# A decoder layer on 8 cores: later order of softplus, and staggered tiles in two LayerNorm loops

## The chip, the cores and the metric

The program runs on the eight cores of one Trainium2 chip. Each core takes one batch element of 2048 tokens through the whole layer; the cores exchange nothing. The metric is the device time of the slowest core in microseconds (us). The profile shows one execution on that core. PE is TensorE (matmuls; PEld its weight loads), DVE is VectorE, ACT is ScalarE, POOL is GpSimd, SP is SyncE, which here only issues transfers.

## What is computed

The reference, cut to what matters for the change (D = 1024, 8 heads of 64, alpha = 2^(1/4)):

```python
proj = x @ w_in                      # pool | q | k | v | two gates
z = q @ k.T / 8                      # per head, causal, 128-query blocks
log_rem = where(causal, log_sigmoid(-z), 0)        # = -softplus(z)
later = reverse_cumsum(log_rem) - log_rem
a = where(causal, exp(log_sigmoid(z) + later), 0)  # stick-breaking weights
attn = a @ v
merged = sigmoid(gate_pool)*(pooled @ w_pu) + sigmoid(gate_attn)*(attn @ w_au)
x = layer_norm(alpha*x + merged @ w_o, ln1_g, ln1_b)
logits = x @ [w_rg | w_re]           # 4 groups, 32 experts
x = layer_norm(alpha*x + moe(x) + sigmoid(x @ w_pg)*(p @ w_pp), ln2_g, ln2_b)
```

## The kernel before

The kernel is written by hand in a list of operations. Each names its engine and the buffers that it reads and writes. Each engine runs its own operations strictly in the order of the list; before an operation it waits for the last writer of what it reads, and for the last writer and the readers of what it overwrites. So the order in the source is the order on every engine, and an operation that waits holds back everything behind it on its engine. There is no scheduler.

The stages follow each other: transposing x, projections, attention (D), gating (E), the first LayerNorm with the router's logits (F), routing, the gated extra input, 32 experts (H), the last LayerNorm with the output (J). Three of them matter here.

**Attention (D).** A unit is one head, one half of 1024 queries and one block of 128 keys; there are 192 units, and keys run from last to first. A unit on the diagonal has 128 to 1024 query columns (first the last key block, with 128 columns, then 256, and so on to 1024): 8 of 8 units in the first half of a head, and 8 of 16 in the second. The other 64 units have all 1024 columns. Three functions make a unit. `stage1` computes scores into `Zb` on PE (L411), then on ACT `Eb = exp(z)` (L414) and `SPb = ln(1 + Eb)` (L416, the softplus), and on the diagonal masks 128 columns of `SPb` on POOL (L419). `stage2` sums on PE into the single buffer `PBp`: a triangle times `SPb` (L432), ones times the running sum `Sb` (L435) and the scores once more (L437); ACT turns this into the weights `Ab = exp(-PBp)` (L443). On POOL it clears `Sb` at the first unit of a half (L430), clears the columns of `Ab` left of the diagonal, where there are any within the half of 512 (L442), and masks 128 columns of `Ab` (L446); DVE adds `SPb` to `Sb` (L449). `stage3` multiplies `Ab` by the values on PE (L460) and at the last key block copies the result out on DVE (L464). `Zb`, `Eb`, `SPb` and `Ab` have two buffers each, `PBp` and `Sb` one. The loop staggers the three functions over units:

```python
for it in range(nu + 2):
    if it < nu:
        stage1(units[it], it)
    if 0 <= it - 1 < nu:
        stage2(units[it - 1], it - 1)
    if 0 <= it - 2 < nu:
        stage3(units[it - 2], it - 2)
```

**First LayerNorm (F).** For each of 16 tiles of 128 tokens: SP loads x; PE multiplies with `w_o`, 16 matmuls into one of two buffers `Y` (L578); DVE adds alpha*x and sums the row into `rbuf` (L582); then the statistics in `ln_stats`: ACT squares and sums (L554), DVE makes the mean, its square and the variance (L556, L558, L560), ACT takes Ln and Exp for the inverse deviation (L562, L564), DVE the shift (L566). ACT normalises (L585), POOL multiplies by g and adds b (L587, L588), ACT writes alpha times this to `ACC` (L589). PE transposes the tile into the single buffer `psT` (L591); ACT copies each half to `XT` (L595), and after it DVE copies the same half for the router (L597, which lists `psT` as written and so waits for L595 of that half); PE multiplies with the router's weights (L600), and DVE adds the bias (L602). `rbuf`, `x1b` (the normalised tile) and `xr` (x) have two buffers each.

**Last LayerNorm (J).** For each of 16 tiles: DVE sums the row (L795), ACT squares and sums (L797) and puts the squares, which nobody needs, into the output buffer `ob`; DVE and ACT make the statistics (L799 to L809); ACT normalises into `ob` (L811), DVE multiplies by g (L813), POOL adds b (L814), SP stores the tile (L815). `ob` has two buffers, used in turn:

```python
P.add("act", lambda e, ...: e.activation(out=ob[b], in_=acc_i, func=AF.Square, accum_out=st[:, 1:2]),
      reads=[("ACC", i)], writes=[("ob", b), ("st2", i, 1)])
```

Of the kernel before, what the change touches and what calls it, by code (L numbers as in the profile page):

```python
# [8 lines left out]
AF = mybir.ActivationFunctionType  # L9
ALU = mybir.AluOpType  # L10
# [3 lines left out]
D = 1024  # L14
# [145 lines left out]
def build(dbg=False, upto=None):  # L160
# [29 lines left out]
    with ExitStack() as es:  # L190
# [213 lines left out]
        def stage1(u, ui):  # L404
# [5 lines left out]
            for (a, b) in pieces(c0):  # L410
# [4 lines left out]
                  reads=[("Z", zb)], writes=[("E", zb)])  # L415
            P.add("act", lambda e: e.activation(out=SPb[zb][:, c0:], in_=Eb[zb][:, c0:], func=AF.Ln, bias=1.0),  # L416
# [152 lines left out]
        for i in range(NT):  # L569
            b = i % 2  # L570
            yb = ps[:, b * 1024:(b + 1) * 1024]
            rbuf, x1b, x1Tf = rbufs[b], x1bs[b], x1Tfs[b]
            rk, xk, tk = ("rbuf", b), ("x1b", b), ("x1Tf", b)
            alias = ["wo_st"] if b == 1 else []
            P.add("sp", lambda e, i=i, b=b: e.dma_start(out=xr[b], in_=x_d[i * 128:(i + 1) * 128, :]), writes=[("xr", b)])
            for hh in range(2):
                for k in range(8):
                    P.add("pe", lambda e, i=i, hh=hh, k=k, yb=yb: e.matmul(yb[:, hh * 512:(hh + 1) * 512], lhsT=MG[:, k, i * 128:(i + 1) * 128],  # L578
                                                                         rhs=wo_bf[:, k, hh * 512:(hh + 1) * 512], start=(k == 0), stop=(k == 7)),
                          reads=["MG", "wo_bf"], writes=[("Y", b)])  # L580
            st = STT[:, i, :]
            P.add("dve", lambda e, b=b, yb=yb, st=st, rbuf=rbuf: e.scalar_tensor_tensor(out=rbuf, in0=xr[b], scalar=ALPHA, in1=yb, op0=ALU.mult, op1=ALU.add, accum_out=st[:, 0:1]),  # L582
                  reads=[("xr", b)], writes=[rk, ("st", i, 0), ("Y", b)] + alias)
            ln_stats(i, rbuf, rk, st, sqb, "sqb")
            P.add("act", lambda e, st=st, rbuf=rbuf, x1b=x1b: e.activation(out=x1b, in_=rbuf, func=AF.Identity, scale=st[:, 6:7], bias=st[:, 7:8]),  # L585
                  reads=[rk, ("st", i, 6), ("st", i, 7)], writes=[xk] + alias)
            P.add("pool", lambda e, x1b=x1b: e.tensor_tensor(out=x1b, in0=x1b, in1=g_bc, op=ALU.mult), reads=[xk, "g_bc"], writes=[xk])  # L587
# [203 lines left out]
        for i in range(NT):  # L791
# [73 lines left out]
```

How the kernel before makes its waits and increments, by code:

```python
        def run_engine(e, eng):  # L121
            for op in self.ops[e]:
                for (y, i) in plan[op]:
                    eng.wait_ge(semof(y, i), self.ops[y][i].semval)
                ins = op.fn(eng)
                if op.milestone:
                    if e == "sp":
                        ins.then_inc(sems["sp"][op.idx % K], 16)
                    else:
                        ins.then_inc(sems[e], 1)
            if e == "sp":
                n = len(self.ops["sp"])
                for i in range(max(0, n - K), n):
                    eng.wait_ge(sems["sp"][i % K], self.ops["sp"][i].semval)
```

## Time and profile before

| what | before |
|---|---|
| median of the runs | 4345.99 us (4344.64 to 4347.34, two runs) |
| the profiled execution, its own time | 4345.06 us |
| its span on the slowest core (the others 4333.3 to 4343.0) | 4343.5 us |
| stage D, from the first L414 to the barrier's end | 581.6 us |
| stage F, from the first L578 to the last L602 | 370.2 us |
| stage J, from the first L795 to the end | 109.0 us |

The span is the time from the first to the last instruction of the core; the execution's own time is 1.6 us longer, and all sums are made against it. Of every row the first number is the start, the second the duration. "Idle before" is how long the engine had nothing to do, with what ended that. Lines are those of the kernel before.

### The profile page before, as it was taken

What the parts mean: (1) busy time and instruction counts of PE and PEld (TensorE: products, weight loads), DVE (VectorE), ACT (ScalarE), POOL (GpSimd) and SP (SyncE); (2) the same over time, 40 slices, a digit from 0 to 9 for tenths busy, and PEclk for the clock granted to TensorE, in tenths of its full rate; (3) what the DMA queues carried; (4) which work ended last, traced back from release to release, by engine and by line L of the source; (5) the groups of instructions that cost most, each with busy time, mean ns of one, the idle gap of its engine ahead of it and who ended that gap; (6) DMA issues with size and microseconds to landing.
All of it is one profiled execution on the core that took longest, in us unless ns stands there. A gap on an engine that the chain in (4) does not pass through costs nothing.

```text
span 4343.5 us, 48622 instructions; the slowest of 8 cores (4333.3 to 4343.5 us)
## 1 busy us (share of the span) xinstructions
PE 3616.5 (83%) x16288; PEld 1659.7 (38%) x16288; DVE 1503.5 (35%) x2211; ACT 967.7 (22%) x1480; POOL 787.4 (18%) x710
## 2 busy tenths in 40 slices
PE   4676666496544489999999999999999999999990
PEld 3232222142332234444444444444444444444440
DVE  1421111121111224444444444444444444444445
ACT  1257767421222111111111111111111111111114
POOL 2213222232122241111111111111111111111103
PEclk9898989798656689999999999999999999999995
DMA  5000000211000241221221221221222122122001
GB/s 170 0 1 1 1 1 1 77 41 55 20 25 20 70 153 61 95 78 59 97 78 59 97 78 59 89 87 59 68 90 76 59 97 78 59 97 78 30 1 77
DMA packets 127362, 264.93 MB, mean 61 GB/s; under 512 B 5776, under 2 KB 8592, under 8 KB 127120
## 3 DMA queue, kind: packets, MB, share of 16 engines
q1 hardware_dynamic: 127120, 261.84, 18.0%
q8 instruction: 136, 2.23, 0.2%
q14 instruction: 106, 0.87, 0.1%
HBM read 253.43 MB, written 8.39 MB: 60 GB/s over the span
## 4 chain that ended last, share of the span: by engine, by line
PE 75%; ACT 9%; issue 5%; POOL 4%; DMA 3%; DVE 3%; ACTq 0%; POOLq 0%; DVEq 0%; SPq 0%
PE ps L751 41%; PE ps L767 20%; ACT arena L414 3%; PE ps L510 3%; ACT arena L416 2%; PE ps L578 2%; ACT arena L443 2%; PE ps L600 1%; PE ps L516 1%; PE ps L695 1%; PE ps L311 1%; POOL arena L587 1%; POOL arena L588 1%; DMA arena<-x 1%; DMA arena<-w_in 1%
## 5 line engine op out<-in xcount | busy, mean ns | idle before, releaser
L751 PE MATMUL ps<-arena 128*128 128x512 bf16 x8192 | 1793.3, 380 | 19.5 <-POOL arena L735 19.5
L751 PEld LDWEIGHTS ps<-arena 128*128 128x128 bf16 x8192 | 802.4, 98 | 989.9 <-issue 26.0
L767 PE MATMUL ps<-arena 128*128 128x512 bf16 x4096 | 904.8, 379 | 0.0
L755 DVE TENSOR_TENSOR arena<-ps,arena 128x512 bf16<-128x512 f32 x512 | 354.2, 692 | 1430.7 <-PE ps L751 1430.7
L754 ACT ACTIVATE arena<-ps 128x512 f32<-128x512 f32 x512 | 305.7, 597 | 2335.2 <-PE ps L751 2335.2
L770 DVE SCALAR_TENSOR_TENSOR arena<-ps,arena 128x512 f32<-128x512 f32 x1024 | 767.5, 751 | 123.9 <-PE ps L767 98.0
L735 POOL CAST arena<-arena 128x2048 bf16<-128x2048 f32 x192 | 361.8, 1893 | 2162.6 <-PE ps L751 1479.0
L767 PEld LDWEIGHTS ps<-arena 128*128 128x128 bf16 x4096 | 400.8, 98 | 483.2
L432 PE MATMUL ps<-arena 128*128 128x512 bf16 (+3 forms) x320 | 119.2, 373 | 194.4 <-ACT arena L443 192.0
L449 DVE TENSOR_TENSOR arena<-arena 128x1024 bf16<-128x1024 bf16 (+7 forms) x176 | 92.1, 523 | 469.8 <-PE ps L435 219.5
L443 ACT ACTIVATE arena<-ps 128x128 bf16<-128x128 f32 (+2 forms) x192 | 147.7, 769 | 128.3 <-POOL arena L442 100.8
L591 PE MATMUL ps<-arena 128*128 128x128 f32 x128 | 31.0, 424 | 166.5 <-POOL arena L588 166.5
L416 ACT ACTIVATE arena<-arena 128x128 bf16<-128x128 f32 (+2 forms) x192 | 155.1, 808 | 23.8 <-ACT arena L414 1.2
L414 ACT ACTIVATE arena<-ps 128x128 f32<-128x128 f32 (+2 forms) x192 | 147.6, 769 | 5.6 <-PE ps L411 5.3
L510 PE MATMUL ps<-arena 128*128 128x512 bf16 x512 | 119.3, 387 | 34.5 <-POOL arena L494 34.5
L432 PEld LDWEIGHTS ps<-arena 128*128 128x128 bf16 x320 | 31.3, 98 | 295.6 <-issue 284.8
L437 PE MATMUL ps<-arena 128*128 128x512 bf16 (+3 forms) x320 | 120.7, 377 | 0.0
L435 PE MATMUL ps<-arena 128*128 128x512 bf16 (+3 forms) x304 | 117.3, 386 | 0.0
L460 PE MATMUL ps<-arena 128*128 128x512 bf16 x320 | 111.1, 413 | 5.7 <-POOL arena L446 2.4
L578 PE MATMUL ps<-arena 128*128 128x512 bf16 x256 | 90.6, 532 | 29.9 <-POOL arena L550 29.9
L419 POOL TENSOR_TENSOR arena<-arena 128x128 bf16<-128x128 bf16 x128 | 55.8, 436 | 285.7 <-ACT arena L416 261.9
L411 PE MATMUL ps<-arena 128*128 128x512 bf16 (+3 forms) x320 | 101.3, 385 | 2.5 <-POOL arena L378 2.5
(136 smaller groups left out, 1712.5 us busy)
## 6 DMA issues: line engine op xcount, KB each, us to landing
arena<-w_eg SPq DMA_DIRECT2D x64, 1024.0 KB, 5.9
arena<-w_eu SPq DMA_DIRECT2D x64, 1024.0 KB, 6.9
arena<-w_ed SPq DMA_DIRECT2D x64, 1024.0 KB, 8.1
arena<-x SPq DMA_DIRECT2D x32, 512.0 KB, 3.7
arena<-w_in SPq DMA_DIRECT2D x8, 2048.0 KB, 11.0
out<-arena SPq DMA_DIRECT2D x16, 512.0 KB, 2.6
arena<-w_o SPq DMA_DIRECT2D x2, 2048.0 KB, 9.7
arena<-w_pg SPq DMA_DIRECT2D x2, 2048.0 KB, 7.9
```

What stands on the lines that cost most here:

```text
L414: P.add("act", lambda e: e.activation(out=Eb[zb][:, c0:], in_=Zb[zb][:, c0:], func=AF.Exp, scale=-1.0), reads=[("Z", zb)], writes=[("E", zb)])
L416: P.add("act", lambda e: e.activation(out=SPb[zb][:, c0:], in_=Eb[zb][:, c0:], func=AF.Ln, bias=1.0), reads=[("E", zb)], writes=[("SP", zb)])
L432: P.add("pe", lambda e, a=a, b=b: e.matmul(PBp[:, a:b], lhsT=triU, rhs=SPb[zb][:, a:b], start=True, stop=False), reads=[("SP", zb), "cbf"] ...
L443: P.add("act", lambda e: e.activation(out=Ab[zb][:, c0:], in_=PBp[:, c0:], func=AF.Exp, scale=-1.0), reads=["PB"], writes=[("A", zb)])
L510: P.add("pe", lambda e, k=k, bi=bi, slot=slot, pbs=pbs, cc=cc, tc=tc: e.matmul(bank(pbs + bi), lhsT=gw[slot][:, k, cc * 128:(cc + 1) * 128 ...
L578: P.add("pe", lambda e, i=i, hh=hh, k=k, yb=yb: e.matmul(yb[:, hh * 512:(hh + 1) * 512], lhsT=MG[:, k, i * 128:(i + 1) * 128], rhs=wo_bf[: ...
L735: P.add("pool", lambda e, sv=sv, dst=dst: e.tensor_copy(out=dst, in_=sv), reads=[("stg", s)], writes=[("slot", sk)])
L751: P.add("pe", lambda e, k=k, bk=bk, wv=wv, dc=dc, tc=tc: e.matmul(bank(bk), lhsT=wv[:, k, dc * 128:(dc + 1) * 128], rhs=XT[:, k, tc * 512: ...
L754: P.add("act", lambda e, q=q: e.activation(out=sgx[q], in_=bank(GB[q]), func=AF.Silu), reads=[("ps", GB[q])], writes=[("sgx", q)])
L755: P.add("dve", lambda e, q=q, hb=hb, dc=dc: e.tensor_tensor(out=hT[hb][:, dc, :], in0=bank(UB[q]), in1=sgx[q], op=ALU.mult), reads=[("ps", ...
L767: P.add("pe", lambda e, dc=dc, bk=bk, ti=ti, hh=hh, hb=hb, wd=wd: e.matmul(bank(bk), lhsT=hT[hb][:, dc, ti * 128:(ti + 1) * 128], rhs=wd[: ...
L770: P.add("dve", lambda e, bk=bk, i=i, hh=hh, e_=e_: e.scalar_tensor_tensor(out=ACC[:, i, hh * 512:(hh + 1) * 512], in0=bank(bk), scalar=CMB ...
```

## The change

Nothing is added to or taken from the computation, and no buffer is added; three loops issue their operations in another order. In D, the softplus and its mask leave `stage1` for a function `stage1b`, which the loop calls between `stage2` of the unit before and `stage3`. In F, a tile's work is cut in three (load, matmuls and residual; statistics, normalising and `ACC`; transposes, copies and logits), and the loop issues part a of tile n, part b of tile n-1 and part c of tile n-2. In J it is cut in two: sums and statistics of tile n are issued before normalising, scaling and storing of tile n-1.

```diff
                   reads=[("Z", zb)], writes=[("E", zb)])
+
+        def stage1b(u, ui):
...
             P.add("act", lambda e: e.activation(out=SPb[zb][:, c0:], in_=Eb[zb][:, c0:], func=AF.Ln, bias=1.0),
                   reads=[("E", zb)], writes=[("SP", zb)])
             if diag:
...
             if 0 <= it - 1 < nu:
                 stage2(units[it - 1], it - 1)
+            if it < nu:
+                stage1b(units[it], it)
             if 0 <= it - 2 < nu:
...
-        for i in range(NT):
+        def f_stage_a(i):   # load x, 16 matmuls into Y, residual add on DVE
...
+        def f_stage_b(i):
+            b, yb, rbuf, x1b, x1Tf, rk, xk, tk, alias, st = f_vars(i)
             ln_stats(i, rbuf, rk, st, sqb, "sqb")
...
+            P.add("pool", lambda e: e.tensor_tensor(out=x1b, in0=x1b, in1=b_bc, op=ALU.add), reads=[xk, "b_bc"], writes=[xk])
+            P.add("act", lambda e: e.mul(out=ACC[:, i, :], in_=x1b, mul=ALPHA), reads=[xk], writes=[("ACC", i)])
+
+        def f_stage_c(i):   # transposes, copies on ACT and DVE, logits, bias
...
+        for n in range(NT + 2):
+            if n < NT:
+                f_stage_a(n)
+            if 0 <= n - 1 < NT:
+                f_stage_b(n - 1)
+            if 0 <= n - 2 < NT:
+                f_stage_c(n - 2)
...
-        for i in range(NT):
+        def j_s1(i):        # L795 to L809: row sum, Square into ob[i % 2], statistics
...
+        def j_s2(i):        # L811 to L815: normalise, times g, plus b, store
...
+        for n in range(NT + 1):
+            if n < NT:
+                j_s1(n)
+            if n >= 1:
+                j_s2(n - 1)
```

Three places show the new order. First ACT in stage D, at the third and fourth unit of the first head. In the rows L414 is the Exp of the scores, L416 (after the change L422) the softplus, L443 (after: L449) the Exp that makes the weights. Before:

```order
L414 ACTIVATE arena<-ps 128x384
L416 ACTIVATE arena<-arena 128x384
L443 ACTIVATE arena<-ps 128x256
L414 ACTIVATE arena<-ps 128x512
L416 ACTIVATE arena<-arena 128x512
L443 ACTIVATE arena<-ps 128x384
```

and with the change:

```order
L414 ACTIVATE arena<-ps 128x384
L449 ACTIVATE arena<-ps 128x256
L422 ACTIVATE arena<-arena 128x384
L414 ACTIVATE arena<-ps 128x512
L449 ACTIVATE arena<-ps 128x384
L422 ACTIVATE arena<-arena 128x512
```

A unit's softplus now stands behind the weights' Exp of the unit before it; PE's order is what it was, and on POOL the clearing and masking of `Ab` of the unit before now stands ahead of the mask of `SPb`.

Second PE in stage F, from its first tile on. L578 (after: L587) is the matmul with `w_o`, L591 (L605) the transposes, L600 (L614) the router's logits. Before:

```order
L578 MATMUL ps<-arena 128x512 x16
L591 MATMUL ps<-arena 128x128 x8
L600 MATMUL ps<-arena 128x36 x8
L578 MATMUL ps<-arena 128x512 x16
L591 MATMUL ps<-arena 128x128 x8
L600 MATMUL ps<-arena 128x36 x8
```

and with the change:

```order
L587 MATMUL ps<-arena 128x512 x48
L605 MATMUL ps<-arena 128x128 x8
L614 MATMUL ps<-arena 128x36 x8
L587 MATMUL ps<-arena 128x512 x16
L605 MATMUL ps<-arena 128x128 x8
L614 MATMUL ps<-arena 128x36 x8
```

The first transposes now follow the matmuls of three tiles; after that the matmuls of tile n+1 follow the logits of tile n-2. On ACT, a pass is now Square, Ln, Exp, normalise and `ACC` of tile n-1, then both copies of tile n-2.

Third ACT in stage J, at the last tiles; L797 (after: L819) is the Square, L805 and L807 (L827, L829) Ln and Exp, L811 (L838) the normalising. The semaphores in brackets are what each waits for; s_dma is the store of the tile two before, which used the same `ob`. Before:

```order
L797 ACTIVATE arena<-arena 128x1024 [waits s_pool,s_dve,s_dma5]
L805 ACTIVATE arena<-arena 128x1 [waits s_dve]
L807 ACTIVATE arena<-arena 128x1 [waits s_act]
L811 ACTIVATE arena<-arena 128x1024 [waits s_act,s_dve]
L797 ACTIVATE arena<-arena 128x1024 [waits s_pool,s_dve,s_dma6]
```

and with the change:

```order
L819 ACTIVATE arena<-arena 128x1024 [waits s_pool,s_dve,s_dma5]
L827 ACTIVATE arena<-arena 128x1 [waits s_dve]
L829 ACTIVATE arena<-arena 128x1 [waits s_act]
L838 ACTIVATE arena<-arena 128x1024
L819 ACTIVATE arena<-arena 128x1024 [waits s_dve,s_pool,s_dma6]
```

The rows look alike, but L838 is now the normalising of the tile before the Square ahead of it, and it waits for nothing of its own any more.

## Rows read from the trace of the kernel before

**Rows 1.** The page: busy time of each engine, and the clock in 40 slices.

```profile
PE 3616.5 (83%) x16288; PEld 1659.7 (38%) x16288; DVE 1503.5 (35%) x2211; ACT 967.7 (22%) x1480; POOL 787.4 (18%) x710
PEclk9898989798656689999999999999999999999995
```

**Rows 2.** Busy time by stretch: D, F, J; then clock, DMA share, GB/s.

```profile
254.50:836.10 581.60, 381.55 (x1581) 153.47 (x1580) 109.78 (x191) 426.22 (x576) 148.68 (x368) 0.89 0.00 1
1071.20:1441.40 370.20, 176.34 (x640) 112.00 (x640) 55.04 (x144) 81.71 (x129) 74.80 (x32) 0.62 0.08 23
4234.50:4343.50 109.00, 0.00 (x0) 0.00 (x0) 60.84 (x113) 46.01 (x81) 37.58 (x16) 0.52 0.19 77
```

**Rows 3.** Timeline of one full unit in stage D: start, duration, engine, line.

```profile
824.14 1.01 ACT L414 ACTIVATE arena<-ps 128x1024 f32<-128x1024 f32 x1
824.39 0.38 PE L432 MATMUL ps<-arena 128*128 128x512 bf16 x1 [0.71 <-ACT arena L443]
...
825.30 1.06 ACT L416 ACTIVATE arena<-arena 128x1024 bf16<-128x1024 f32 x1
825.46 0.38 PE L437 MATMUL ps<-arena 128*128 128x512 bf16 x1
...
826.27 1.00 ACT L443 ACTIVATE arena<-ps 128x1024 bf16<-128x1024 f32 x1
827.17 1.01 ACT L414 ACTIVATE arena<-ps 128x1024 f32<-128x1024 f32 x1
```

**Rows 4.** Timeline of one diagonal block of eight units in D: ACT, then POOL.

```profile
542.71 1.02 ACT L443 ACTIVATE arena<-ps 128x1024 bf16<-128x1024 f32 x1 [1.07 <-PE ps L437]
...
546.42 0.28 ACT L443 ACTIVATE arena<-ps 128x128 bf16<-128x128 f32 x1 [1.90 <-POOL arena L442]
...
567.41 1.02 ACT L443 ACTIVATE arena<-ps 128x1024 bf16<-128x1024 f32 x1 [1.12 <-PE ps L437]
...
544.66 0.42 POOL L419 TENSOR_TENSOR arena<-arena 128x128 bf16<-128x128 bf16 x1 [2.45 <-PE ps L460]
...
545.91 0.42 POOL L442 MEMSET arena<- 128x384 bf16 x1
```

**Rows 5.** Busy time and clock of two stretches of D, on the diagonal.

```profile
549.00:552.00 3.00, 2.22 (x7) 0.95 (x8) 0.36 (x1) 1.99 (x5) 1.19 (x4) 0.50 0.00 0
585.00:588.00 3.00, 1.50 (x8) 0.84 (x9) 0.18 (x1) 2.36 (x3) 0.82 (x3) 1.00 0.00 0
```

**Rows 6.** Timeline of one pass of stage F.

```profile
1113.92 3.60 PE L600 MATMUL ps<-arena 128*128 128x36 f32 x16 [1.67 <-DVE arena L597]
...
1117.33 5.75 PE L578 MATMUL ps<-arena 128*128 128x512 bf16 x16
...
1123.25 1.22 DVE L582 SCALAR_TENSOR_TENSOR arena<-arena,ps 128x1024 f32<-128x1024 f32 x1 [5.43 <-PE ps L578]
...
1125.83 0.16 DVE L560 SCALAR_TENSOR_TENSOR arena<-arena 128x1 f32<-128x1 f32 x1 [0.82 <-ACT arena L554]
...
1133.23 1.06 ACT L589 ACTIVATE arena<-arena 128x1024 f32<-128x1024 f32 x1 [5.05 <-POOL arena L588]
...
1135.32 0.59 ACT L595 CAST arena<-ps 128x512 bf16<-128x512 f32 x1 [0.27 <-PE ps L591]
```

**Rows 7.** Timeline of one pass of stage J.

```profile
4313.73 1.06 ACT L797 ACTIVATE arena<-arena 128x1024 f32<-128x1024 f32 x1 [2.61 <-DVE arena L795]
...
4315.61 0.20 ACT L807 ACTIVATE arena<-arena 128x1 f32<-128x1 f32 x1
...
4316.17 1.24 ACT L811 ACTIVATE arena<-arena 128x1024 f32<-128x1024 f32 x1 [0.36 <-DVE arena L809]
4317.51 1.23 DVE L813 TENSOR_TENSOR arena<-arena 128x1024 f32<-128x1024 f32 x1 [1.44 <-ACT arena L811]
...
4318.88 2.35 POOL L814 TENSOR_TENSOR arena<-arena 128x1024 f32<-128x1024 f32 x1 [3.94 <-DVE arena L813]
```

**Rows 8.** The 16 stores of the output, from issue to landing.

```profile
DMA to landing us min/median/max: 2.6/2.6/3.6
```

More of the change, by code:

```diff
@@ L567, in ln_stats, with f_vars @@
                   reads=[("st", i, 2), ("st", i, 6)], writes=[("st", i, 7)])
-        for i in range(NT):
+        def f_vars(i):
             b = i % 2
[L571 to L575, printed above, removed]
+            return (b, ps[:, b * 1024:(b + 1) * 1024], rbufs[b], x1bs[b], x1Tfs[b], ("rbuf", b), ("x1b", b), ("x1Tf", b),
+                    (["wo_st"] if b == 1 else []), STT[:, i, :])
@@ L584, in build @@
             ln_stats(i, rbuf, rk, st, sqb, "sqb")
-            P.add("act", lambda e, st=st, rbuf=rbuf, x1b=x1b: e.activation(out=x1b, in_=rbuf, func=AF.Identity, scale=st[:, 6:7], bias=st[:, 7:8]),
+            P.add("act", lambda e: e.activation(out=x1b, in_=rbuf, func=AF.Identity, scale=st[:, 6:7], bias=st[:, 7:8]),
                   reads=[rk, ("st", i, 6), ("st", i, 7)], writes=[xk] + alias)
-            P.add("pool", lambda e, x1b=x1b: e.tensor_tensor(out=x1b, in0=x1b, in1=g_bc, op=ALU.mult), reads=[xk, "g_bc"], writes=[xk])
@@ L588, in build @@
-            P.add("pool", lambda e, x1b=x1b: e.tensor_tensor(out=x1b, in0=x1b, in1=b_bc, op=ALU.add), reads=[xk, "b_bc"], writes=[xk])
-            P.add("act", lambda e, i=i, x1b=x1b: e.mul(out=ACC[:, i, :], in_=x1b, mul=ALPHA), reads=[xk], writes=[("ACC", i)])
+            P.add("pool", lambda e: e.tensor_tensor(out=x1b, in0=x1b, in1=g_bc, op=ALU.mult), reads=[xk, "g_bc"], writes=[xk])
+            P.add("pool", lambda e: e.tensor_tensor(out=x1b, in0=x1b, in1=b_bc, op=ALU.add), reads=[xk, "b_bc"], writes=[xk])
@@ L806, in build @@
                   reads=[("st2", i, 4)], writes=[("st2", i, 5)])
[L807 removed]
+            P.add("act", lambda e: e.activation(out=st[:, 6:7], in_=st[:, 5:6], func=AF.Exp, scale=-0.5),
                   reads=[("st2", i, 5)], writes=[("st2", i, 6)])
[L809 removed]
+            P.add("dve", lambda e: e.scalar_tensor_tensor(out=st[:, 7:8], in0=st[:, 2:3], scalar=-1.0, in1=st[:, 6:7], op0=ALU.mult, op1=ALU.mult),
@@ L815, in build @@
-            P.add("sp", lambda e, i=i, b=b: e.dma_start(out=out_d[i * 128:(i + 1) * 128, :], in_=ob[b]), reads=[("ob", b)])
+        def j_s2(i):
+            b = i % 2
+            st = STT2[:, i, :]
+            acc_i = ACC[:, i, :]
+            P.add("act", lambda e: e.activation(out=ob[b], in_=acc_i, func=AF.Identity, scale=st[:, 6:7], bias=st[:, 7:8]),
+                  reads=[("ACC", i), ("st2", i, 6), ("st2", i, 7)], writes=[("ob", b)])
+            P.add("dve", lambda e: e.tensor_tensor(out=ob[b], in0=ob[b], in1=g_bc, op=ALU.mult), reads=[("ob", b), "g_bc"], writes=[("ob", b)])
+            P.add("pool", lambda e: e.tensor_tensor(out=ob[b], in0=ob[b], in1=b_bc, op=ALU.add), reads=[("ob", b), "b_bc"], writes=[("ob", b)])
+            P.add("sp", lambda e: e.dma_start(out=out_d[i * 128:(i + 1) * 128, :], in_=ob[b]), reads=[("ob", b)])
```

41 lines of the change are left out of this document (21 added, 20 removed).

## The prediction

> **What bounds the kernel now.** I read the page first: PE is busy for 83% of the span, and its clock is full in the last 23 of 40 slices, most of which are the experts [rows 1]. The change doesn't touch that stage. What it touches is D, F and J, which take 582, 370 and 109 us [rows 2], so these are read by their own waits, on the timeline.
>
> In D, ACT is busy for 426 of 582 us [rows 2]. A full unit shows the pattern: Exp of the scores, softplus, weights' Exp, and 3.03 us from one L414 to the next [rows 3]. ACT never idles there. PE starts its sums 0.15 us after the weights' Exp of the unit before has ended (826.27 - 3.03 + 1.00 = 824.24, against 824.39), and the last of the six ends at 825.84 [rows 3]; the reader is to see that all this lies beside ACT's next two instructions. On the diagonal ACT does wait: 1.90 us for the clearing L442, which stands on POOL behind the mask L419, which waits for the softplus of the next unit [rows 4].
>
> In F a pass is one chain through four engines, with almost nothing beside it: 370 us for 16 tiles, 23.1 each, with PE's clock at 0.62 [rows 2]. J is a chain of DVE and ACT; POOL's add, the store and its landing lie beside the next tile [rows 7, 8].
>
> **D, full units (64).** Before, the sums had their softplus a whole weights' Exp ahead. Now ACT runs the weights' Exp, then the softplus, and only then can PE sum, and the next weights' Exp needs those sums. The loop is: softplus 1.06; 0.15 to PE; six matmuls, 825.46 + 0.38 - 824.39 = 1.45; 0.09 to ACT (an estimate, from POOL's clearing, 545.91 + 0.42, to 546.42 [rows 4]); weights' Exp 0.90 until ACT can issue the next (827.17 - 826.27) [rows 3]. That is 3.65 us. The Exp of the next scores, 1.01, lies under the 1.69 of PE's part and costs nothing. 0.62 more, times 64: **+40 us**.
>
> **D, diagonal units (128, in 16 blocks of 8).** One block took 567.41 - 542.71 = 24.70 us [rows 4]. With the change POOL clears and masks `Ab` ahead of the softplus's mask, so most waits for L442 go; in their place softplus, mask, sums and weights' Exp are serial. For a unit of 256 to 1024 columns: the weights' Exp of the unit before until the next issue, 0.18 to 0.82 (durations of 0.28 to 1.02 by width [rows 4], less the overlap of 0.10); the softplus, 0.04 longer than an Exp of its width [rows 3]; the mask 0.42 with 0.15 on either side and 0.09 before ACT, 0.81; three matmuls over all columns, at full clock 0.21 per 512 columns, and 0.17 at the end. Over seven units: 3.5 + 5.2 + 5.7 + 6.8 = 21.2. The first unit still waits for both clearings on POOL: 0.90 for the Exp before, 0.32 softplus, 0.15, from the mask's start to the clearing's end 545.91 + 0.42 - 544.66 = 1.67 [rows 4], 0.09: 3.1. Together 24.3, which is -0.4 a block, **-6 us**, if the clock is full.
>
> It isn't always: one stretch on the diagonal ran at 0.50, another at 1.00 [rows 5], and D's mean is 0.89 [rows 2], so about a fifth of D ran at the lower level. Before, slow matmuls lay largely beside ACT or POOL; now they are on the chain. At the lower level a unit's three sums cost w x 3/2400 us more: 0.48 at 384 columns, 0.64 at 512, 1.12 at 896. If about the same share stays slow, that is 2.4 us a block (these three and part of 640): **+38 us**. Bounds: 0 with a full clock, and 5.3 a block, +84, with every unit from 384 columns on at the lower level. I take 38, as PE's share in D falls, which is no reason for a better clock, while the stretch at 585 held the full clock with PE busy for 0.50, less than the new full units will have (ten matmuls of 0.21 in 3.65, 0.58) [rows 5]. D in all: **+72**, between +34 and +118.
>
> A row speaks against so high a price: an ACT instruction that depends on nothing starts 0.10 before the end of the one ahead (827.17 against 826.27 + 1.00), while the softplus started 0.15 after the Exp on which it depends [rows 3]. The new order puts an independent instruction between the two. The Trainium skill (ScalarE: Activation LUTs, section What ACT_TABLE_LOAD costs) has such an overlap too: back-to-back ACTIVATEs overlap by about 93 ns. By that rule alone D would get faster, which is rival (a); the trace agrees with its size.
>
> **F.** The parts are staggered, but the engines' queues tie them. On PE pass n is matmuls(n), transposes(n-2), logits(n-2). Logits(n-2) wait for the copies on DVE, these for those on ACT (the `psT` key), which stand on ACT behind the `ACC` write of tile n-1. That waits for POOL's two operations, these for the normalising, this for DVE's statistics of n-1, and those stand on DVE behind the residual add of tile n, which waits for matmuls(n). Matmuls(n+1) stand behind logits(n-2). So a pass stays one chain. What leaves it: the Square (from the add to L560 took 1125.83 - 1123.25 = 2.58; the add with its sum, 1.3, and two small DVE operations will take 1.85), and the transposes (from L589 to the second copy took 1135.32 - 1133.23 = 2.09; the `ACC` write, 0.97, and one copy, 0.6, will take 1.57) [rows 6]. That is 1.2 a pass: 22.9 (1135.32 + 1.5 - 1113.92, where 1.5 is DVE's copy and the step to PE) becomes 21.7.
>
> Of the 18 passes 13 are whole. The head: second add at 8.6 us (two tiles of matmuls), L560 at 10.4, a function table's load 1.3, to the `ACC` write 7.4 (1133.23 - 1125.83), then 0.97, Square 1.3 and 7.4 for tile 1, then 1.57 + 1.5: logits at 32. The tail from the logits of tile 13: 4.4 to L560, 7.4, 1.57 + 1.5, logits 3.6, transposes and copies 3.6, logits and bias 3.9: 26. 32 + 13 x 21.7 + 26 = 340 against 370: **-30 us**. Matmuls to add took 5.9 [rows 6]; it is 3.6 at full clock (16 of 0.21 and 0.2) and 7.0 at the lower level, which over 13 passes moves the term to between -60 and -15. The loads of x keep their place on SP and have most of a pass to land.
>
> **J.** Now the Square of tile n+1 stands on ACT right behind the normalising of tile n-1, and it writes the `ob` that tile n-1's store reads. Before, a whole tile lay between store and Square. The chain is now: Square to Exp 1.88; Exp to normalising 0.29 (an estimate, from Ln to Exp, 0.20 and a step); 1.34 to DVE; 1.37 to POOL; POOL 2.35 [rows 7]; 0.07 to SP and 0.15 back to ACT (estimates from the steps above); landing 2.6 [rows 8]. That is 10.05 a tile, where 16 tiles took 109.0 [rows 2], 6.4 apart. The first such wait is at tile 2, 16.4 us into J (two Squares, then the chain); 13 passes, 130.7; then two normalisings, POOL twice and the last store, 12.5. 159.6 - 109.0 = **+51 us**; with the longest landing, 3.6, +64; with half of the landing hidden, +34. DVE's sum of the next tile lies under POOL's add.
>
> **Sum.** 72 - 30 + 51 = +93. The profiled execution's 4345.1 + 93 = **4438 us**; it lies 0.9 under the median, so that is +2.1%.
>
> **Rivals.** (a) ACT stays the bound in D and the dependence goes: 0.25 x 192 = -48, with -30 and +51 it is 4318, on the other side. For it: ACT never idles on full units. Against: PE's part would have to be under the Exp that covers it, 1.01 instead of 1.69 [rows 3]; from there on it decides.
>
> (b) F overlaps as the loop is written. ACT's own pass is then the bound: Square 1.3, 7.4 to the `ACC` write, 0.97, two copies 1.2, 10.9 us [rows 6]; 18 x 10.9 = 196, -174, and 4345 + 72 - 174 + 51 = 4294. It needs logits free of the `ACC` write ahead; keys and order rule that out, unless I misread them.
>
> (c) D's clock is full throughout: 34 - 30 + 51 gives 4400. For it: the stretch at 585; against it, the one at 549 [rows 5].
>
> (d) The full units fall to the lower level too: 64 x 1.28 = +82 more, 4520. PE's 0.58 against 0.50 at full clock speaks against it [rows 5].
>
> (e) The stores hardly hold J, and it is left with DVE's 60.8 us [rows 2], -48: 72 - 30 - 48, 4339. The wait on the store's semaphore in the order speaks against it.
>
> **How the numbers follow.** The forecast has 0.72, (c) 0.10, (d) 0.08, (a) 0.02, (b) 0.04, (e) 0.04. A measurement here tells about 2%, 87 us, from no change. The forecast's terms spread by some 30 us about +93, so 0.58 of its chance, 0.42, lies above 87; with (d) slower has 0.50. Faster by 2% would be under 4259, below every case: 0.02 for what I don't see. Within 2%: 0.48. The range of 4385 to 4495 is D at +45, F at -45, J at +40, and D at +105, F at -15, J at +60. It holds (c) and leaves out (a), (b), (e), half of (d) and the ends of the forecast, 0.2.
>
> **What would show it.** In D, on full units, ACT idles some 0.7 us ahead of each weights' Exp, released by PE; units are 3.65 apart; the waits for L442 are gone but for the first unit of a half. In F a pass is 21.7 us, and DVE's statistics start right after an add. In J the Square starts after a store's landing, 10 us after the one before, and J takes 160. The prediction is wrong if full units stay near 3.0 apart, F's passes are near 11, or J's under 8.

## The result and the profile after

The ratio of after to before is **1.0273 [1.0259, 1.0287]**: slower by 2.7%. The profiled execution took 4463.4 us with a span of 4461.9 on the slowest core (the others 4447.8 to 4460.5), against 4345.1 and 4343.5 before: +118. Some executions of any of these kernels have one die at a lower clock; the comparisons leave them out, and of the last kernel below, whose profiled execution was one of them, only the stages are read from the profile.

First the page of the changed kernel, its first part and the clock in 40 slices.

```profile
PE 3647.5 (82%) x16288; PEld 1664.1 (37%) x16288; DVE 1501.4 (34%) x2211; ACT 950.1 (21%) x1480; POOL 785.2 (18%) x710
PEclk8887778789766589999999999999999999999985
```

Against [rows 1] no engine has more work but PE, +31 us, and PE's instructions are the same 16288; they took longer. The digits say where: slices 3 to 7 had 8 and 9 and now have 7 and 8, and those are stage D. Slices 16 to 38, most of them the experts, stand as they were.

Busy time by stretch of the changed kernel: D, F, J, in the columns of [rows 2].

```profile
251.50:940.30 688.80, 433.89 (x1583) 168.30 (x1582) 111.04 (x192) 413.73 (x576) 145.78 (x369) 0.79 0.00 1
1171.00:1511.60 340.60, 157.10 (x640) 102.67 (x640) 54.35 (x144) 78.43 (x129) 74.80 (x32) 0.65 0.08 25
4304.40:4461.90 157.50, 0.00 (x0) 0.00 (x0) 59.68 (x113) 44.25 (x81) 38.29 (x16) 0.51 0.13 53
```

D is measured here up to the start of the barrier's own clearing, which by the same measure is 583.9 us before. (The 581.6 of the table further up ends with the last weights' Exp, at 836.1, and not with the barrier; the clearing starts at 838.4.) So the +118 is D +104.9, F -29.6, J +48.5, and -5.4 in what lies between. ACT's work in D even shrank, 426 to 414, but its share of the stretch fell from 0.73 to 0.60: it no longer bounds D.

What it waits for is in the groups of instructions, the weights' Exp, before and then after (busy time, mean, then idle time before it and what ended that).

```profile
L443 ACT ACTIVATE arena<-ps 128x128 bf16<-128x128 f32 (+2 forms) x192 | 147.7, 769 | 128.3 <-POOL arena L442 100.8 <-PE ps L437 21.8 <-PE ps L411 4.4
```

```profile
L449 ACT ACTIVATE arena<-ps 128x128 bf16<-128x128 f32 (+2 forms) x192 | 148.8, 775 | 271.1 <-PE ps L443 243.0 <-POOL arena L448 26.3 <-PE ps L466 1.9
```

The change does take away the wait for the clearing on POOL, 100.8 to 26.3. It puts 243.0 us of waiting for the sums in its place, where 21.8 were.

**A full unit in D.** The timeline of the changed kernel, ACT's and PE's rows, answering to [rows 3].

```profile
665.91 1.02 ACT L449 ACTIVATE arena<-ps 128x1024 bf16<-128x1024 f32 x1 [0.78 <-PE ps L443]
666.83 1.05 ACT L422 ACTIVATE arena<-arena 128x1024 bf16<-128x1024 f32 x1
667.78 1.02 ACT L414 ACTIVATE arena<-ps 128x1024 f32<-128x1024 f32 x1
...
668.02 0.38 PE L438 MATMUL ps<-arena 128*128 128x512 bf16 x1 [1.35 <-ACT arena L422]
...
669.10 0.38 PE L443 MATMUL ps<-arena 128*128 128x512 bf16 x1
...
669.58 1.02 ACT L449 ACTIVATE arena<-ps 128x1024 bf16<-128x1024 f32 x1 [0.78 <-PE ps L443]
```

The loop closes: weights' Exp, softplus, 0.14 later the first sum, the last sum ends at 669.48, 0.10 later the next weights' Exp. It is 3.67 from one to the next. Over the eight units of a head they are 29.3 to 29.8 us, against 23.8 before in the mean, 0.71 a unit.

**The diagonal.** The timeline of the changed kernel at the last units of a block (ACT, POOL, PE): first the sums of the unit with 768 columns, then the unit with 1024 columns. Below it are three stretches of 3 us with busy time and clock, as in [rows 5].

```profile
639.76 0.37 PE L438 MATMUL ps<-arena 128*128 128x256 bf16 x1 [1.17 <-POOL arena L448]
...
641.21 0.63 PE L443 MATMUL ps<-arena 128*128 128x512 bf16 x1
...
641.94 0.81 ACT L449 ACTIVATE arena<-ps 128x768 bf16<-128x768 f32 x1 [2.18 <-PE ps L443]
...
646.96 0.92 ACT L449 ACTIVATE arena<-ps 128x896 bf16<-128x896 f32 x1 [2.29 <-PE ps L443]
647.78 1.05 ACT L422 ACTIVATE arena<-arena 128x1024 bf16<-128x1024 f32 x1
...
648.97 0.42 POOL L425 TENSOR_TENSOR arena<-arena 128x128 bf16<-128x128 bf16 x1 [0.52 <-ACT arena L422]
...
649.65 0.38 PE L438 MATMUL ps<-arena 128*128 128x512 bf16 x1 [1.19 <-POOL arena L425]
...
651.20 1.02 ACT L449 ACTIVATE arena<-ps 128x1024 bf16<-128x1024 f32 x1 [1.46 <-PE ps L443]
```

```profile
611.00:614.00 3.00, 2.84 (x9) 1.32 (x10) 0.56 (x1) 0.72 (x2) 0.07 (x1) 0.50 0.00 0
614.00:617.00 3.00, 1.80 (x10) 0.74 (x9) 0.00 (x0) 1.90 (x3) 0.99 (x3) 0.98 0.00 0
...
638.00:641.00 3.00, 1.83 (x7) 0.77 (x6) 0.00 (x0) 1.76 (x3) 1.10 (x3) 0.50 0.01 3
```

Softplus, mask, sums and weights' Exp follow each other, as in the prediction. In the last unit the step from the mask's end (649.39) to PE's start is 0.26, not 0.15; over all units on the diagonal it is 0.20 in the mean. The sums of the unit with 768 columns take 2.08 us (639.76 to 641.84), and those of the unit with 1024 columns only 1.45 (649.65 to 651.10): the first ran at 0.50, PE's lower level of 1.2 GHz, the second at the full clock. In these two blocks, from 599 to 647, PE stood at 0.50 in 13 of 16 such stretches, and within them it rose only behind the busiest, 611 to 614. The second of them has the lowest clock of all blocks, 0.55; in the mean of the 16 blocks it is 0.68, against 0.84 before. On the full units it is 1.00 before, and 1.00 after but for one of the eight heads, 0.95. A block of eight units takes 28.1 us in the mean of 16 (27.3 to 29.4), against 24.4 before (23.7 to 25.3).

**A pass of F.** The timeline of the changed kernel, from one residual add to the next, answering to [rows 6].

```profile
1299.27 1.22 DVE L590 SCALAR_TENSOR_TENSOR arena<-arena,ps 128x1024 f32<-128x1024 f32 x1 [4.58 <-PE ps L587]
...
1302.04 1.24 ACT L596 ACTIVATE arena<-arena 128x1024 f32<-128x1024 f32 x1 [0.36 <-DVE arena L574]
...
1308.34 1.06 ACT L600 ACTIVATE arena<-arena 128x1024 f32<-128x1024 f32 x1 [5.05 <-POOL arena L599]
1309.30 1.24 ACT L609 CAST arena<-ps 128x512 bf16<-128x512 f32 x2
...
1310.43 1.06 ACT L562 ACTIVATE arena<-arena 128x1024 bf16<-128x1024 f32 x1
...
1311.60 3.60 PE L614 MATMUL ps<-arena 128*128 128x36 f32 x16 [11.63 <-DVE arena L611]
...
1315.00 6.42 PE L587 MATMUL ps<-arena 128*128 128x512 bf16 x16
...
1321.60 1.22 DVE L590 SCALAR_TENSOR_TENSOR arena<-arena,ps 128x1024 f32<-128x1024 f32 x1 [6.10 <-PE ps L587]
```

The `ACC` write L600 waits 5.05 for POOL, and behind it on ACT stand the copies L609 of another tile, whose `psT` had long been ready. PE waits 11.63 us for them. The Square L562, which the prediction took off the chain, runs beside DVE's copies. The last twelve passes are 21.67 us in the mean, against 23.10 before.

**A pass of J.** The timeline of the changed kernel, answering to [rows 7], and from the view of the stores who waited for them (us, times) and their landing [rows 8].

```profile
4350.07 1.06 ACT L819 ACTIVATE arena<-arena 128x1024 f32<-128x1024 f32 x1 [6.66 <-DMA out<-arena]
...
4351.94 0.20 ACT L829 ACTIVATE arena<-arena 128x1 f32<-128x1 f32 x1
4352.05 1.23 ACT L838 ACTIVATE arena<-arena 128x1024 f32<-128x1024 f32 x1
...
4353.38 1.23 DVE L840 TENSOR_TENSOR arena<-arena 128x1024 f32<-128x1024 f32 x1 [0.97 <-ACT arena L838]
...
4354.75 2.34 POOL L841 TENSOR_TENSOR arena<-arena 128x1024 f32<-128x1024 f32 x1 [7.52 <-DVE arena L840]
...
4356.10 1.00 DVE L823 TENSOR_TENSOR arena<-arena 128x1 f32<-128x1 f32 x1
4357.16 10.21 SPq L842 DMA_DIRECT2D out<-arena  x2
4359.95 1.06 ACT L819 ACTIVATE arena<-arena 128x1024 f32<-128x1024 f32 x1 [6.67 <-DMA out<-arena]
```

```profile
ACT arena L819: 93.5, 14
...
DMA to landing us min/median/max: 2.6/2.7/2.8
```

The store is issued at 4357.16, and 2.79 later the Square starts that had waited for its landing. A tile takes 9.88 us, of which ACT idles 6.66; 14 of 16 Squares wait so.

### The profile page after: what moved, and what is told of

It reads as the page before. It is cut to its first block, busy times and chain, and to the rows that moved or that the text cites. A ratio compares the mean times of both kernels' runs of the same rounds, so it can differ in the third digit from the quotient of the medians.

```text
span 4461.9 us, 48467 instructions; the slowest of 8 cores (4447.8 to 4461.9 us)
## 1 busy us (share of the span) xinstructions
PE 3647.5 (82%) x16288; PEld 1664.1 (37%) x16288; DVE 1501.4 (34%) x2211; ACT 950.1 (21%) x1480; POOL 785.2 (18%) x710
## 4 chain that ended last, share of the span: by engine, by line
PE 78%; ACT 6%; POOL 5%; issue 4%; DMA 4%; DVE 2%; POOLq 0%; ACTq 0%; SPq 0%; DVEq 0%
PE ps L773 40%; PE ps L789 20%; ACT arena L422 3%; PE ps L518 2%; PE ps L438 2%; PE ps L587 2%; PE ps L441 2%; PE ps L443 2%; PE ps L614 1%; PE ps L717 1%; PE ps L524 1%; PE ps L311 1%; DMA out<-arena 1%; POOL arena L598 1%; POOL arena L599 1%
## 5 line engine op out<-in xcount | busy, mean ns | idle before, releaser
L773 PEld LDWEIGHTS ps<-arena 128*128 128x128 bf16 x8192 | 802.2, 98 | 990.2 <-issue 26.2
L438 PE MATMUL ps<-arena 128*128 128x512 bf16 (+3 forms) x320 | 128.9, 403 | 252.5 <-ACT arena L422 89.0
L449 ACT ACTIVATE arena<-ps 128x128 bf16<-128x128 f32 (+2 forms) x192 | 148.8, 775 | 271.1 <-PE ps L443 243.0
L614 PE MATMUL ps<-arena 128*128 128x36 f32 x256 | 57.6, 407 | 175.9 <-DVE arena L611 175.9
L422 ACT ACTIVATE arena<-arena 128x128 bf16<-128x128 f32 (+2 forms) x192 | 153.3, 799 | 0.1
L414 ACT ACTIVATE arena<-ps 128x128 f32<-128x128 f32 (+2 forms) x192 | 147.6, 769 | 3.4 <-PE ps L411 2.5
L443 PE MATMUL ps<-arena 128*128 128x512 bf16 (+3 forms) x320 | 133.4, 417 | 0.0
L441 PE MATMUL ps<-arena 128*128 128x512 bf16 (+3 forms) x304 | 128.6, 423 | 0.0
L614 PEld LDWEIGHTS ps<-arena 128*128 128x128 f32 x256 | 55.8, 330 | 179.8 <-issue 179.8
L411 PE MATMUL ps<-arena 128*128 128x512 bf16 (+3 forms) x320 | 118.0, 443 | 2.0 <-POOL arena L378 2.0
L587 PE MATMUL ps<-arena 128*128 128x512 bf16 x256 | 85.2, 509 | 29.6 <-POOL arena L558 29.6
```

The source lines that it names most:

```text
L438: P.add("pe", lambda e, a=a, b=b: e.matmul(PBp[:, a:b], lhsT=triU, rhs=SPb[zb][:, a:b], start=True, stop=False), reads=[("SP", zb), "cbf"] ...
L441: P.add("pe", lambda e, a=a, b=b: e.matmul(PBp[:, a:b], lhsT=ones_bf, rhs=Sb[:, a:b], start=False, stop=False), reads=["S", "cbf"], writes ...
L443: P.add("pe", lambda e, a=a, b=b: e.matmul(PBp[:, a:b], lhsT=NKTp[:, h, kb * 128:(kb + 1) * 128], rhs=QT[:, m, hf * 1024 + a: hf * 1024 + ...
L587: P.add("pe", lambda e, hh=hh, k=k: e.matmul(yb[:, hh * 512:(hh + 1) * 512], lhsT=MG[:, k, i * 128:(i + 1) * 128], rhs=wo_bf[:, k, hh * 51 ...
L773: P.add("pe", lambda e, k=k, bk=bk, wv=wv, dc=dc, tc=tc: e.matmul(bank(bk), lhsT=wv[:, k, dc * 128:(dc + 1) * 128], rhs=XT[:, k, tc * 512: ...
```

## The experiments

All are edits of the kernel before unless they say otherwise. The stages, in us, each from its own profiled execution, with the ratio to the kernel before and its 95% interval where there is one:

| kernel | D (clock) | F | J | span | ratio |
|---|---|---|---|---|---|
| before | 583.9 (0.89) | 370.2 | 109.0 | 4343.5 | |
| after | 688.8 (0.79) | 340.6 | 157.5 | 4461.9 | 1.0273 [1.0259, 1.0287] |
| d_only | 685.3 (0.82) | 372.6 | 108.5 | 4442.1 | 1.0236 [1.0211, 1.0261] |
| f_only | 584.9 | 340.3 | 108.7 | 4308.7 | 0.9918 [0.9878, 0.9958] |
| j_only | 584.3 | 372.7 | 157.0 | 4388.4 | 1.0109 [1.0085, 1.0134] |
| j_scratch | 685.6 (0.81) | 340.9 | 102.3 | 4405.7 | 1.0152 [1.0128, 1.0177] |
| d_mask_late | 604.2 (0.81) | 372.9 | 108.7 | 4358.5 | 1.0060 [1.0026, 1.0094] |
| d_clear_early | 483.0 (0.98) | 372.0 | 108.6 | 4241.9 | 0.9748 [0.9651, 0.9845] |
| d_fill | 657.6 (0.92) | 370.2 | 108.3 | 4413.9 | one run, 4415.5 |
| f_acc_late | 584.4 (0.90) | 249.8 | 108.6 | 4219.7 | one run, 4221.2 |
| j_skew | 581.3 (0.91) | 370.8 | 85.7 | 4316.5 | two runs, 4318.0 and 4322.8 |
| best | 482.7 (0.98) | 246.8 | 85.4 | | 0.9432 [0.9413, 0.9450] |

### One part of the change alone

d_only, f_only and j_only each take one loop of the change:

```diff
 # d_only
+            if it < nu:
+                stage1b(units[it], it)      # softplus and its mask, behind stage2
 # f_only
-        for i in range(NT):
+        for n in range(NT + 2):             # f_stage_a(n), f_stage_b(n - 1), f_stage_c(n - 2)
 # j_only
-        for i in range(NT):
+        for n in range(NT + 1):             # j_s1(n), j_s2(n - 1)
```

> The kernel before with the new order in D alone. If the three loops are independent, as the sum in the prediction takes them, the time is 4345 + 105 = 4450, since D went from 583.9 to 688.8 us in the trace of the change; F stays 370 and J 109. Rival: the loss is not D's own but a clock that all stages share; then D alone loses clearly less than 105.

> The kernel before with the new order in F alone. Independent loops: 4345 - 30 = 4315, F at 341 us with passes of 21.7. Rival (the tiles overlap and something else in the changed kernel held F back): F near 200, time near 4170.

> The kernel before with the new order in J alone. Independent loops: 4345 + 48 = 4393, J at 157 us with some 10 us from Square to Square, each ended by a store's landing.

D alone costs +101 in its stage, F alone gains 29.9, J alone costs 48.0: together +119, where the three stages of the whole change moved by +124. Their profiled executions, 4443.7, 4310.3 and 4390.0, differ from 4345.1 by +99, -35 and +45, together +109 of the +118. (The other runs lie close, but for two of f_only's eight, 4321.6 and 4348.2.) So the three parts hardly touch each other. Rivals (a) to a faster D, (b) to an F of 200 us and (e) to an unharmed J are out.

### J: is it the store?

j_scratch is the changed kernel with two buffers of its own for the squares that nobody needs. The squares are written elsewhere; besides that, the first two tiles also wait for the last user of that memory (the "+ ...").

```diff
+        jsq = [R(46, 4), R(50, 4)]
-            P.add("act", ... out=ob[b], in_=acc_i, func=AF.Square, ...), writes=[("ob", b), ("st2", i, 1)])
+            P.add("act", ... out=jsq[b], in_=acc_i, func=AF.Square, ...), writes=[("jsq", b), ("st2", i, 1)] + ...)
```

> The changed kernel, all three loops, but the Square of J writes its squares, which nobody reads, to two buffers of its own instead of the output buffers. If the store's landing is what makes J long, J falls from 157 to about 102 us: its pass is then normalising to DVE 1.34, times g 1.15, row sum 1.24, Square to Exp 1.88, Exp to normalising 0.3, 5.9 us, little under the 6.4 of before; time 4463 - 55 = 4408. Rival: the staggered order itself (POOL's adds holding up DVE, or ACT's order) makes J long; then J stays above 140 and the time near 4450.

The timeline of this kernel, the Squares of two tiles in a row:

```profile
4344.73 1.06 ACT L820 ACTIVATE arena<-arena 128x1024 f32<-128x1024 f32 x1 [2.56 <-DVE arena L818]
...
4350.67 1.06 ACT L820 ACTIVATE arena<-arena 128x1024 f32<-128x1024 f32 x1 [2.56 <-DVE arena L818]
```

They wait for DVE's row sum, not for a store, and stand 5.94 apart instead of 9.88. J falls from 157.5 to 102.3, so the write into `ob` is the whole of J's loss, and the staggering by itself is worth 6.6 us against before.

### D: the order on ACT, the mask, and the clock

d_mask_late leaves the softplus where it was and moves only its mask behind `stage2`: POOL's new order without ACT's.

```diff
-            if diag:                       # in stage1
+        def stage1b(u, ui):                # called between stage2 and stage3
+            if diag:
                 P.add("pool", ... out=SPb[zb][:, c0:c0 + 128], ... in1=mask01, op=ALU.mult)
```

> Stage D alone; the softplus is back in its early place on ACT, and only its mask on POOL stays where the change puts it, behind clearing and mask of the unit before. If the late softplus is what costs, full units go back to 3.0 us and D loses at least the 45 us of these; diagonal blocks go from 28.0 to some 25 (two masks of 0.42 are still in a row between weights' Exp and sums). D about 600 to 615, time near 4370. Rival: the order on POOL is what costs; then D stays near 689.

The group of the weights' Exp in this kernel:

```profile
L449 ACT ACTIVATE arena<-ps 128x128 bf16<-128x128 f32 (+2 forms) x192 | 147.3, 767 | 108.4 <-PE ps L443 93.4 <-POOL arena L448 12.0 <-PE ps L411 1.6
```

The wait for POOL's clearing is gone here too, 12.0, and the wait for PE is 93.4 instead of 243.0. D is +20, so of the +101 of d_only about 81 belong to the softplus behind the weights' Exp and 20 to POOL's new order. The clock of D is 0.81 here and 0.82 in d_only, so a low clock by itself doesn't make D long by 100 us. What differs is how much of the sums ACT has to wait for.

d_fill is d_only with the scores' matmuls issued twice on diagonal units (the second writes the same again), so that PE has more to do there.

```diff
+            for rep_ in range(2 if diag else 1):
                 for (a, b) in pieces(c0):
                     P.add("pe", ... e.matmul(Zb[zb][:, a:b], ...)
```

> Stage D alone with the change's order, but on the diagonal the score matmuls are issued twice, into the same place, while PE waits for the softplus: more work, none of it on the chain if the clock is full. If the low clock makes part of the loss, the clock over D rises from 0.79 to 0.9 or more, diagonal blocks go from 28.0 toward the 25.2 of full clock, and D from 689 to about 650. Rival: the clock adds nothing, the chain is bound by its steps; then D stays at 689 or gets longer.

The window of D in this kernel:

```profile
253.30:910.90 657.60, 404.28 (x1738) 173.42 (x1772) 110.98 (x192) 413.57 (x576) 145.89 (x368) 0.92 0.00 1
```

With 192 more matmuls PE is busy no longer than in d_only (404 against 416 us; some 36 records are missing here, which is under 10 us), with a clock of 0.92 instead of 0.82, and D is 27.7 us shorter. A diagonal block takes 26.2 us instead of 27.9; the full units are as they were. The sums of the units with 640 and 768 columns, which take 1.78 and 2.08 in the changed kernel at 0.50, take about 1.0 and 1.2 here at 1.00. It is one run; the step in D is far above what other kernels with the same D differ by (685.3, 685.6, 688.8).

d_clear_early goes the other way. It leaves the softplus in `stage1` and issues the two clearings of a unit ahead of the next unit's `stage1`, and so ahead of its mask on POOL: it aims at the wait of [rows 4] alone.

```diff
+        def stage0(u, ui):
+            if kb == 8 * hf + 7:
+                P.add("pool", lambda e: e.memset(Sb, 0.0), writes=["S"])       # was in stage2
+            if c0 > c0b:
+                P.add("pool", lambda e: e.memset(Ab[zb][:, c0b:c0], 0.0), ...)  # was in stage2
         for it in range(nu + 2):
+            if 0 <= it - 1 < nu:
+                stage0(units[it - 1], it - 1)
             if it < nu:
                 stage1(units[it], it)
```

> Stage D alone, the order of the kernel before, but the clearing of the weights' and the running sum's buffers goes on POOL ahead of the softplus's mask instead of behind it. If the wait for that clearing, 100.8 us of ACT's idle time in the kernel before, is the wait that sets the diagonal blocks, D falls by most of it, to 480 to 510, time near 4255. Rival: behind it lies PE or the mask of the next unit, and D falls by under 30.

The timeline of ACT in this kernel over one diagonal block, its start, the first weights' Exp and its end; then the group of the weights' Exp and the window of D:

```profile
554.32 1.02 ACT L438 ACTIVATE arena<-ps 128x1024 bf16<-128x1024 f32 x1 [1.13 <-PE ps L435]
...
556.04 0.26 ACT L438 ACTIVATE arena<-ps 128x128 bf16<-128x128 f32 x1
...
571.41 1.02 ACT L438 ACTIVATE arena<-ps 128x1024 bf16<-128x1024 f32 x1 [1.13 <-PE ps L435]
```

```profile
L438 ACT ACTIVATE arena<-ps 128x128 bf16<-128x128 f32 (+2 forms) x192 | 146.0, 760 | 29.1 <-PE ps L435 18.7 <-POOL arena L470 10.4
...
254.20:737.20 483.00, 347.68 (x1582) 145.58 (x1582) 111.19 (x192) 417.60 (x576) 146.05 (x369) 0.98 0.00 1
```

The block shown takes 17.1 us and is the shortest; in the mean of 16 a block takes 18.1 where it took 24.4, and sixteen times 6.3 make the 101 us by which D is shorter. ACT's idle time ahead of the weights' Exp fell from 128.3 to 29.1 us, of which the wait for the clearing fell from 100.8 to 10.4: nearly all of the gain is that wait. The clock of D rose too, from 0.89 to 0.98; what that adds by itself, no run separates.

### F: what holds a pass

f_acc_late is f_only with one ACT operation issued later: the `ACC` write of tile n-1 comes behind the copies of tile n-2.

```diff
         for n in range(NT + 2):            # f_stage_a(n), f_stage_b(n - 1), f_stage_c(n - 2), then
-            P.add("act", ... e.mul(out=ACC[:, i, :], in_=x1b, mul=ALPHA) ...)   # in f_stage_b
+            if 0 <= n - 1 < NT:
+                f_acc(n - 1)                                                   # the same, behind f_stage_c
```

> Stage F alone with the change's order, but the write of a tile's ACC goes on ACT behind the copies of the tile before it, so that these no longer wait for POOL. If that place is what ties the passes, a pass goes from 21.7 to about 16 (matmuls to add 5.9, to statistics 1.85, to normalising 1.1, its 1.25, two copies 1.2, 1.5, logits 3.3) and F from 341 to about 255, time near 4230. Rival: PE's order (logits ahead of the next matmuls) binds by itself and passes stay above 20.

The timeline of this kernel (normalising, copies, logits, `ACC` write), then the window of F:

```profile
1203.16 1.24 ACT L588 ACTIVATE arena<-arena 128x1024 f32<-128x1024 f32 x1 [0.41 <-DVE arena L566]
1204.31 1.29 ACT L600 CAST arena<-ps 128x512 bf16<-128x512 f32 x2
...
1206.61 3.60 PE L605 MATMUL ps<-arena 128*128 128x36 f32 x16 [6.00 <-DVE arena L602]
...
1209.46 1.06 ACT L612 ACTIVATE arena<-arena 128x1024 f32<-128x1024 f32 x1 [3.86 <-POOL arena L591]
```

```profile
1070.80:1320.60 249.80, 157.46 (x640) 102.79 (x640) 54.31 (x144) 78.30 (x129) 75.02 (x32) 0.70 0.11 34
```

The copies now start right behind the normalising, and PE's logits run while POOL still works. A pass is 15.5 us in the mean of the last twelve. Of the 120 us that the staggering gives with this order, one misplaced operation held 90.

### J, staggered further, and all together

j_skew puts the squares into buffers of their own and staggers J so that one pass issues: normalising of n-2, row sum of n, small statistics of n-1, Square of n, scaling and store of n-2.

```diff
-        for i in range(NT):
+        for n in range(NT + 2):            # j_norm(n-2), j_s1(n), j_s1b(n-1), j_sq(n), j_s2(n-2)
```

> Stage J alone: own buffers for the squares, and three tiles staggered so that on ACT a pass is normalising of tile n-2, Ln and Exp of n-1, Square of n, and on DVE row sum of n, statistics of n-1, times g of n-2. If what is left in J is the chain normalising, times g, row sum, Square that runs through both queues (5.9 us a tile), this order breaks it, and a pass is DVE's own work, 60/16 = 3.8, with waits some 4.5: J about 77 us, time near 4313. Rival: POOL's add (2.35 a tile, and DVE held up beside it) sets the pass; then J stays near 100.

The normalisings of three tiles in this kernel's timeline:

```profile
4264.33 1.24 ACT L833 ACTIVATE arena<-arena 128x1024 f32<-128x1024 f32 x1 [0.88 <-DMA out<-arena]
...
4269.10 1.24 ACT L833 ACTIVATE arena<-arena 128x1024 f32<-128x1024 f32 x1 [0.82 <-DMA out<-arena]
...
4274.15 1.24 ACT L833 ACTIVATE arena<-arena 128x1024 f32<-128x1024 f32 x1 [1.03 <-DMA out<-arena]
```

J is 85.7, not the 77 expected: a tile takes mostly 4.8 to 5.0 us, since with passes this short the store of two tiles before is late for the normalising, by 0.8 to 1.0 each time. That wait was left out of the expectation.

best is d_clear_early, f_acc_late and j_skew in one kernel.

> The three better orders together: D with the early clearing, F with the late ACC write, J with own buffers for the squares and three tiles staggered. If the stages are independent, the savings add: D -102, F -125, J -32, 4345 - 259 = 4086, a ratio of 0.940.

Its runs are 4094.9 to 4100.3, ratio 0.9432 [0.9413, 0.9450]: 5.7% faster than before and 8% below the changed kernel. The stages are those of the single edits (482.7, 246.8, 85.4), so the three gains add, as expected (4086 and 0.940 by the sum).

## Why the prediction was right, and where a size was off

**What bounds the kernel** was read rightly. (The full clock is on slices 16 to 39 of [rows 1] and not on "the last 23"; nothing hangs on it.) D, F and J moved, by +105, -30 and +48 against the forecast +72, -30 and +51, and what lies between by only -5. The sum was +93; it is +118. The measured D is at the upper end of what the range allowed for it, +105; F and J came out near the middle, and so the total stayed inside.

**D, full units: +40, measured +45.** The loop of softplus, sums and weights' Exp was worked out at 3.65 and is 3.67. The rest is the reference: [rows 3] show a unit of 3.03, and the mean before is 2.97. Taking a group's mean instead of one unit would have given +44.

**D, diagonal: -6 and +38, measured +60.** This is the term that was mis-sized. The trace of the changed kernel gives every step of its blocks; here is their mean beside the prediction's working, in us a block:

| step | forecast | measured |
|---|---|---|
| seven units, weights' Exp ahead until the next issue | 3.5 | 3.5 |
| seven units, softplus | 5.2 | 5.1 |
| seven units, mask and the steps around it | 5.7 | 6.2 |
| seven units, sums | 6.8 + 2.4 | 10.1 |
| the first unit | 3.1 | 3.3 |
| the block | 26.7 | 28.1 |

Of the 28 us that are missing, about 14 are the sums, that is the clock. "If about the same share stays slow" did not hold: the sums stood at the lower level on 76 of the 80 units with 256 to 768 columns, and on the 32 with 896 and 1024 mostly not (28 at the full clock). Against 6.8 at full clock that is 3.3 a block, 52 us instead of 38. It lies between the middle value taken and the upper bound of 84, nearer to the middle value. About 9 are the mask with its steps: "0.15 on either side" is 0.20 in the mean on PE's side, which is 6 of them, and the rest are small steps. About 5 come from the one block of [rows 4], 24.70 where the mean was 24.4. The first unit's 3 and the shorter Exp and softplus cancel.

That the full units would keep the full clock came out right, but [rows 5], with which the prediction argued for it, do not carry it: of the two stretches there the one at the lower level has the larger busy share of PE, 0.74 against 0.50.

The waits for the clearing went as said, but for the first unit of a half: 26.3 us are left of 100.8.

**F: -30, measured -29.6.** A pass was to be 21.7 and is 21.67; the head up to the first logits was to be 32 and is 32.2, the tail from the logits of tile 13 was to be 26 and is 26.0. The chain that the prediction followed through the queues is the one in the timeline, and f_acc_late cut it at the place that it named, "on ACT behind the `ACC` write of tile n-1".

**J: +51, measured +48.5.** 10.05 a tile was forecast, 9.88 measured, and j_scratch shows that the store's landing is the cause. The store came out as reckoned: 2.75 from its issue to the Square was forecast, 2.79 measured. What was too long is the step from Exp to normalising: 0.29 was put for it, and it is 0.11 (4351.94 to 4352.05), since the normalising of the tile before does not depend on that Exp.

**The rivals.** (a) ACT stays the bound: its condition, PE's part under an Exp of 1.01, is not met; ACT idles about 0.78 on the full units. The overlap that speaks for it exists: the softplus starts at 666.83, 0.10 before the weights' Exp ahead of it ends. The Trainium skill (ScalarE: Activation LUTs, section What ACT_TABLE_LOAD costs) has back-to-back ACTIVATEs overlap by about 93 ns. The trace agrees. It is 0.1 an instruction on an engine that no longer sets the pace. (b) F overlaps: not as the loop is written; with one operation moved, partly. (c) a full clock throughout D would need 1.00; it is 0.79. (d) full units at the lower level: they ran at 1.00, but for one head at 0.95. (e) the stores hardly hold J: they hold 14 of 16 tiles.

## What to carry to other kernels

Before staggering a loop over in-order engines, write out for each engine what stands ahead of an operation in its queue and what that waits for: one early write that waits for POOL (F), one scratch buffer shared with a store (J), or one short clearing behind a mask (D) decided here between a gain of 5.7% and a loss of 2.7%. An operation that stands early on the bounding engine so that another engine can work beside it (the softplus ahead of the weights' Exp) is not idle order; moving it back puts that other engine on the chain. And where PE's clock is not full, put no more of PE's work on the chain without pricing it at the lower level.

## What the runs showed of the hardware

In the changed kernel the step from the mask's end on POOL to the PE matmul that waits for it has two sizes: 0.14 to 0.15 us on 62 of 127 units on the diagonal and 0.25 to 0.26 on 61; what decides between them stays open. From ACT to PE it is 0.14 on all full units (softplus end 667.88, matmul 668.02), from PE to ACT 0.10 on most of them.

In J a DVE operation on 128 single elements took 1.00 us instead of 0.16 (L823 above; the same operation, L801 of the kernel before, takes 0.16 at its shortest and 1.02 at its longest). It ends at 4357.10, and POOL's add beside it ends at 4357.09: DVE was held until POOL was done. So it is on all 14 tiles that have an add of POOL beside it, each time to within 0.02 us of that add's end; the two tiles without one take 0.16. The Trainium skill (SBUF — State Buffer, section SBUF: two separate sides) says that a DVE operation with two inputs from SBUF and a POOL operation that reads SBUF share a port pair that the first one locks for its whole length. The trace agrees, as the operation ahead, L821, which has one such input, was not held at 0.15. It costs nothing in J as changed, where the store is waited for. In j_scratch the variance waits for it, and it ends 0.13 us after the Square's sum is there.

More matmuls can make a stage shorter: d_fill computes the scores on the diagonal twice, and beside d_only the clock of D is 0.92 instead of 0.82 and D is 28 us shorter.
